# Prompt attention of a hybrid encoder step: POOL's split of the next pair's even head moved ahead of the scaling of the finished pair

## The chip, the cores and the metric

One core of a Trainium2 chip (trn2) runs the whole program. The time is device microseconds of one execution; three executions of the kernel before lie between 3499.94 and 3503.21 us, with a median of 3500.55 us.

## The reference, cut to what matters

The reference is one layer of a streaming encoder: a feed-forward part, a token mixer (a recurrent branch and an attention branch from one projection), and a second feed-forward part, for 1024 prompt tokens and 8 times 16 sample tokens. The change lies in the attention of the prompt, with 16 heads of 64 columns, everything in fp32:

```python
def fox_prompt(q, k, v, logf):
    ft = jnp.swapaxes(jnp.cumsum(logf, axis=1), 1, 2)
    for blk in range(s_len // Q_BLOCK):
        s = jnp.einsum('bqhd,bkhd->bhqk', q[:, q0:q1], k[:, :q1]) * HEAD_DIM ** -0.5
        s = s + ft[:, :, q0:q1, None] - ft[:, :, None, :q1]
        p = jax.nn.softmax(jnp.where(mask, s, -jnp.inf), axis=-1)
        outs.append(jnp.einsum('bhqk,bkhd->bqhd', p, v[:, :q1]))
```

## The kernel before, in words

The program is written by hand for the five engines, each with its own list of instructions, tied by semaphores. It runs stage after stage; the attention of the prompt is one stage among some ten.

To keep fp32 accuracy with the fast fp32 form of TensorE, every operand is split in two: a high part (ACT copies it into a rounded type) and a low part (POOL or DVE subtracts the high part from the original). Products are then summed from high and low parts.

The 16 heads are handled as 8 pairs, pair `i` holding the even head `2i` and the odd head `2i+1`. A pair has 16 steps, `k` = 0 to 15: `k` below 8 is the even head, from 8 the odd one, each step one block of 128 queries. Pairs 1 to 6 are a loop, pairs 0 and 7 stand outside it. The engines work on a pair like this:

- **TensorE** (`att_tensor`) runs the scores two steps ahead of the rest (L1965 to L1967), then transposes the probabilities (L1977) and multiplies by the values (L1996). The scores of an even head start in step 14 of the pair before, those of an odd head in step 6. They wait for `pa_split`, which says that the head's operands are split (L1958).
- **ACT** (`att_scalar`) takes the exponential of each block (L2042), copies the transposed probabilities out as high parts (L2059), and in between splits the next head's keys and queries: `split_head_hi`, L2029 and L2030, for the odd head of this pair after step 1, for the even head of the next pair after step 9. It waits for the keys and queries to have landed (L2027). ACT works in order, so exponentials of later steps stand behind that wait.
- **DVE** (`att_vector`) takes row maxima (L2163), the low parts of the probabilities (L2173), copies finished output blocks out of PSUM (L2182), and takes the inverse of a head's row sums (L2188).
- **POOL** (`att_gpsimd`) does `split_head_lo` (L2079 `k_lo`, L2082 `q_hl`, which sets `pa_split`), `split_values` (L2091, L2093), `add_low` (L2100: the two halves of a head's output are added) and `pair` (L2106 scales the finished pair by the inverse sums, L2123 and L2125 split it into high and low part for the output projection).
- **SP** (`att_sync`) issues every load of the stage, in one fixed order.

There is one buffer of raw keys `kf` and one of raw queries `qf`; a new head is loaded into them only when both parts of the one before have been split. There is also one buffer `lw` in which a pair's output is put together, and one `rb` for the inverse sums, which go out to DRAM (L1911) and come back spread over partitions (L1919). `move_low` (L1926) moves one half of a head's output into `lw` by DMA, and so waits until the pair before has left it (L1924). In SP's order `move_low` stands ahead of the next head's loads:

```python
        def move_low(i, hh):
            eng.wait_ge(sem("pair_split"), i + 1)
            eng.wait_ge(sem("pa_o"), i * 8 + 4 * hh + 4 + 2)
            eng.dma_start(lw[rows, :], ou[hh][other, :])
...
                if not (first and hh == 0):
                    store_inverse(*prev)
                    move_low(*prev)
                if not last:
                    keys_values(i, hh, 2)
                if not (first and hh == 0):
                    load_inverse(*prev)
```

Here `prev` is the head finished last: in the half `hh` = 1 of pair `i` it is head `2i`, and `keys_values(i, 1, 2)` loads head `2i+3`, the odd head of the next pair, after a wait for `pa_split` of head `2i+2` (L1902), with four DMAs (L1890 and L1891, twice) and one for the values (L1884).

Of the kernel before, what the change touches and what calls it, by code (L numbers as in the profile page):

```python
# [58 lines left out]
def program(nc, ctx, a, o):  # L59
# [5 lines left out]
    def sem(name):  # L65
        if name not in S:
            S[name] = ctx.enter_context(nc.semaphore(name))
        return S[name]
# [2007 lines left out]
    def split_head_lo(eng, hd, hh):  # L2076

        eng.wait_ge(sem("pa_hi"), hd + 1)
        eng.tensor_tensor(k_lo[hh][:], kf[:], k_hi[hh][:].bitcast(F32), ALU.subtract).then_inc(sem("pa_k_lo"), 1)  # L2079
        eng.wait_ge(sem("pa_k_lo"), hd + 1)  # L2080
        low = slice(64, 128)
        eng.tensor_tensor(q_hl[hh][low, :], qf[low, :], q_hl[hh][low, :].bitcast(F32), ALU.subtract).then_inc(sem("pa_split"), 1)  # L2082
        eng.wait_ge(sem("pa_split"), hd + 2)

    def split_values(eng, i, hd, hh, first=False):

        main, rest = slice(64 * hh, 64 * hh + 64), slice(64 - 64 * hh, 128 - 64 * hh)
        eng.wait_ge(sem(f"vh_loaded{hh}"), i * 16 + 16)
        if not first:
            eng.wait_ge(sem("pa_vl"), hd * 4 - 4)  # L2090
        eng.tensor_tensor(vs_[hh][:, :, main], vh[hh][:], ones[:, 0:HD].unsqueeze(1).to_broadcast([128, TP // 128, HD]), ALU.mult).then_inc(sem("v_split"), 1)  # L2091
        eng.wait_ge(sem("v_split"), 2 * hd + 1)
        eng.tensor_tensor(vs_[hh][:, :, rest], vh[hh][:], vs_[hh][:, :, main].bitcast(F32), ALU.subtract).then_inc(sem("v_split"), 1)  # L2093

    def add_low(eng, i, hh):

        hd = i * 2 + hh
        rows = slice(64 * hh, 64 * hh + 64)
        eng.wait_ge(sem(f"lw_loaded{hh}"), i * 16 + 16)
        return eng.tensor_tensor(lw[rows, :], ou[hh][rows, :], lw[rows, :], ALU.add).then_inc(sem("pair_added"), 1)  # L2100

    def scale_pair(eng, i):

        eng.wait_ge(sem("pair_added"), i * 2 + 2)
        eng.wait_ge(sem("rb_loaded"), i * 32 + 32)
        eng.tensor_tensor(lw[:], lw[:], rb[:], ALU.mult).then_inc(sem("pair_scaled"), 1)  # L2106
        eng.wait_ge(sem("pair_scaled"), i + 2)

    def att_gpsimd(eng):
        eng.sem_inc(sem("pair_scaled"), 1)  # L2110
        eng.sem_inc(sem("pair_split"), 1)
        eng.sem_inc(sem("pa_split"), 1)
        split_head_lo(eng, 0, 0)
        split_values(eng, 0, 0, 0, first=True)
        eng.wait_ge(sem("a_hi"), NC + 1)
        eng.wait_ge(sem("v_split"), 2)
        eng.tensor_tensor(acts_lo[:, :, TP:T], att_s[:], acts_hi[:, :, TP:T].bitcast(F32), ALU.subtract).then_inc(sem("a_lo"), 1)

        def pair(i):
            scale_pair(eng, i)  # L2120
            hi = acts_hi[:, ds(i, 1), 0:TP].rearrange("p o t -> p (o t)")
            lo = acts_lo[:, ds(i, 1), 0:TP].rearrange("p o t -> p (o t)")
            eng.tensor_copy(hi, lw[:]).then_inc(sem("pair_hi"), 1)  # L2123
            eng.wait_ge(sem("pair_hi"), i + 1)
            eng.tensor_tensor(lo, lw[:], hi.bitcast(F32), ALU.subtract).then_inc(sem("pair_split"), 1)  # L2125

        def body(i, first=False, last=False):
            split_head_lo(eng, i * 2 + 1, 1)
            split_values(eng, i, i * 2 + 1, 1, first=first)
            if not first:  # L2130
                eng.wait_ge(sem("v_split"), i * 4 + 4)
                add_low(eng, i - 1, 1)
                pair(i - 1)
                eng.wait_ge(sem("pair_split"), i + 1)
            if not last:
                split_head_lo(eng, i * 2 + 2, 0)
                split_values(eng, i + 1, i * 2 + 2, 0)
            if not last:
                eng.wait_ge(sem("v_split"), i * 4 + 6)
            add_low(eng, i, 0)  # L2140
            if not last:
                eng.wait_ge(sem("pair_added"), i * 2 + 1)
        body(0, first=True)
        with eng.Fori(1, PAIRS - 1) as i:
            body(i)
        body(PAIRS - 1, last=True)

    def att_vector(eng):
# [325 lines left out]
```

## Time and profile before

| | us |
|---|---|
| median of three runs | 3500.55 |
| lowest and highest | 3499.94, 3503.21 |
| the profiled execution's own time | 3506.55 |
| its span in the trace | 3504.7 |
| PE busy in the span | 3322.5 (95%) |
| DVE, ACT, POOL busy | 1263.6 (36%), 967.3 (28%), 829.6 (24%) |

The profiled execution is one of its own, 6.00 us above the median of the others; durations below come from it. Shares of the whole span are averages over stages with different limits, so the stage is read by itself: it lies between about 2065 and 2390 us from the span's start.

### The profile page before, as it was taken

How to read it: one execution, taken by the hardware profiler on the slowest of the kernel's cores; microseconds unless marked ns; L12 is line 12 of the kernel's file. 1: busy time of each engine (PE TensorE's matmuls, PEld its weight loads, DVE VectorE, ACT ScalarE, POOL GpSimd, SP SyncE). 2: the span in 40 equal slices, each digit the busy share in tenths (PEclk: the TensorE clock that was granted, in tenths of full speed). 3: DMA queues.
4: the chain of work that ended last, by engine and by line, in shares of the span. 5: the costliest groups of instructions: out<-in, count | busy, mean ns of one | idle time of the engine just before them, and what ended most of it. 6: DMA issues, size and time to landing. Idle time of an engine off the chain costs nothing.

```text
span 3504.7 us, 53147 instructions
## 1 busy us (share of the span) xinstructions
PE 3322.5 (95%) x20719; PEld 3152.0 (90%) x20719; DVE 1263.6 (36%) x2485; ACT 967.3 (28%) x1455; POOL 829.6 (24%) x401
## 2 busy tenths in 40 slices
PE   5999999999989999999999987888999999999997
PEld 3999999999979999998877986778989999999996
DVE  5322222222376255242222236663334222332225
ACT  3111111111143333234343336762122111111112
POOL 1222222222201121111110235662113222322220
PEclk7999999999999999999999999999999999999998
DMA  6223222221122231247767646555111111111101
GB/s 208 90 89 103 89 90 96 85 95 36 37 80 74 77 105 57 90 149 240 251 237 249 226 109 116 116 111 200 59 36 55 41 36 36 45 39 48 48 12 55
DMA packets 270692, 351.66 MB, mean 100 GB/s; under 512 B 56701, under 2 KB 206645, under 8 KB 270322
## 3 DMA queue, kind: packets, MB, share of 16 engines
q1 hardware_dynamic: 244146, 316.87, 29.7%
q10 hardware_dynamic: 26432, 33.18, 2.6%
q8 instruction: 83, 1.36, 0.2%
q14 instruction: 31, 0.25, 0.0%
HBM read 297.74 MB, written 48.07 MB: 99 GB/s over the span
## 4 chain that ended last, share of the span: by engine, by line
PE 85%; DVE 4%; POOL 4%; issue 3%; DMA 2%; ACT 2%; SPq 0%; ACTq 0%; POOLq 0%; DVEq 0%
PE psum L296 25%; PE psum L300 25%; PE psum L299 25%; PE psum L1505 1%; PE psum L479 1%; PE psum L1552 1%; DVE h_f L682 1%; PE psum L1519 1%; PE psum L1154 1%; POOL k_lo L2079 1%; POOL q_hl L2082 1%; PE psum L1977 1%; PE psum L1996 1%; DVE psum L677 1%; ACT acts_hi L723 1%
## 5 line engine op out<-in xcount | busy, mean ns | idle before, releaser
L296 PE MATMUL psum<-acts_hi,w_hi 128*128 128x384 f32 x4032 | 1393.6, 346 | 45.7 <-DVE past_rows L333 23.5
L300 PE MATMUL psum<-acts_hi,w_lo 128*128 128x384 f32 x4032 | 1360.3, 337 | 0.0
L299 PE MATMUL psum<-acts_lo,w_hi 128*128 128x384 f32 x4032 | 1359.6, 337 | 0.0
L296 PEld LDWEIGHTS psum<-acts_hi,w_hi 128*128 128x128 f32 x4032 | 762.1, 189 | 83.6 <-issue 58.6
L286 POOL TENSOR_TENSOR w_lo<-w_raw,w_hi 128x2048 fp32r<-128x2048 f32 x105 | 485.9, 4635 | 1302.5 <-ACT w_hi L280 1302.5
L299 PEld LDWEIGHTS psum<-acts_lo,w_hi 128*128 128x128 f32 x4032 | 762.6, 189 | 3.3
L300 PEld LDWEIGHTS psum<-acts_hi,w_lo 128*128 128x128 f32 x4032 | 761.5, 189 | 0.0
L960 DVE TENSOR_TENSOR u_f<-psum,gated 128x384 f32<-128x384 f32 x132 | 73.6, 557 | 1044.9 <-ACT gated L906 1044.9
L993 DVE SCALAR_TENSOR_TENSOR x<-psum,mods,x 128x384 f32<-128x384 f32 (+1 forms) x552 | 314.7, 570 | 190.5 <-PE psum L300 190.5
L280 ACT ACTIVATE w_hi<-w_raw 128x2048 fp32r<-128x2048 f32 x106 | 200.4, 1909 | 598.3 <-PE psum L296 562.4
L929 POOL TENSOR_TENSOR u_lo<-u_f,u_hi 128x384 fp32r<-128x384 f32 x132 | 134.2, 1016 | 939.6 <-ACT u_hi L908 939.6
L296 PE MATMUL psum<-u_hi,w_hi 128*128 128x384 f32 x1056 | 355.3, 336 | 0.0
L300 PE MATMUL psum<-u_hi,w_lo 128*128 128x384 f32 x1056 | 354.9, 336 | 0.0
L299 PE MATMUL psum<-u_lo,w_hi 128*128 128x384 f32 x1056 | 354.7, 336 | 0.0
L906 ACT ACTIVATE gated<-psum 128x384 f32<-128x384 f32 x132 | 64.8, 491 | 913.2 <-PE psum L300 913.2
L296 PEld LDWEIGHTS psum<-u_hi,w_hi 128*128 128x128 f32 x1056 | 198.5, 188 | 0.3
L299 PEld LDWEIGHTS psum<-u_lo,w_hi 128*128 128x128 f32 x1056 | 198.5, 188 | 0.3
L300 PEld LDWEIGHTS psum<-u_hi,w_lo 128*128 128x128 f32 x1056 | 198.5, 188 | 0.0
L1719 DVE COPY kTs<-psum 128x512 f32<-128x512 f32 x64 | 44.3, 692 | 249.9 <-PE psum L1505 249.9
L1977 PE MATMUL psum<-ident,pr 128*128 128x128 f32 x576 | 98.9, 299 | 29.1 <-DVE w_lo L2173 17.3
L2173 DVE TENSOR_TENSOR w_lo<-psum,w_hi 128x512 fp32r<-128x512 f32 (+1 forms) x192 | 101.0, 553 | 47.6 <-ACT w_hi L2059 44.7
L1965 PE MATMUL psum<-k_hi,q_hl 128*128 128x512 f32 (+1 forms) x192 | 75.3, 392 | 39.1 <-POOL q_hl L2082 34.9
(243 smaller groups left out, 2941.8 us busy)
## 6 DMA issues: line engine op xcount, KB each, us to landing
w_raw<-in_ffn_w SPq DMA_DIRECT2D x66, 1024.0 KB, 5.3
kc<-in_cache_k SPq DMA_DIRECT2D x32, 1024.0 KB, 6.6
vc<-in_cache_v SPq DMA_DIRECT2D x16, 2048.0 KB, 7.8
w_raw<-in_w_ada SPq DMA_DIRECT2D x28, 1024.0 KB, 5.0
w_raw<-in_w_in SPq DMA_DIRECT2D x28, 1024.0 KB, 5.4
sp<-sample_bias SPq DMA_DIRECT2D x128, 65.0 KB, 2.4
ada_w<-in_w_ada SPq DMA_DIRECT2D x4, 2048.0 KB, 15.3
w_raw<-in_w_ada_f SPq DMA_DIRECT2D x8, 1024.0 KB, 5.5
```

What stands on the lines that cost most here:

```text
L280: eng.activation(w_hi[st][:], w_raw[raw][:], ACT.Copy).then_inc(sem("w_hi_done"), 1)
L286: eng.tensor_tensor(w_lo[st][:], w_raw[raw][:], w_hi[st][:].bitcast(F32), ALU.subtract).then_inc(sem("w_lo_done"), 1)
L296: pass1 = eng.matmul(out, whi, ahi, start=first, stop=False)
L299: eng.matmul(out, whi, alo, start=False, stop=False)
L300: return eng.matmul(out, wlo, ahi, start=False, stop=last)
L906: eng.activation(gated[n % 2][:], ps[2 * (n % 2)][:, 0:CH], ACT.Silu).then_inc(sem("gated_ready"), 1)
L929: eng.tensor_tensor(u_lo[:, t, tokens_of(c)], u_f[n % 2][:], u_hi[:, t, tokens_of(c)].bitcast(F32), ALU.subtract).then_inc(sem("u_lo_done" ...
L960: eng.tensor_tensor(u_f[n % 2][:], ps[2 * (n % 2) + 1][:, 0:CH], gated[n % 2][:], ALU.mult).then_inc(sem("u_free"), 1)
L993: last = eng.scalar_tensor_tensor(xt[:, d, t0:t0 + cp], bank[:, 0:cp], mods[:, gate, d, 0:1], xt[:, d, t0:t0 + cp], ALU.mult, ALU.add)
L1965: eng.matmul(out, lhs, k_hi[hh][:, c0:c1], start=True, stop=False)
L1977: last = eng.transpose(ps[bank_of(k, n)][:, 128 * (kb - k0):128 * (kb - k0) + 128], pr[k % 4][:, 128 * kb:128 * kb + 128], ident[:])
L2173: eng.tensor_tensor(pT_lo[q % 2][:, k0:k1, cols_], ps[bank_of(k, n)][:, 0:128 * (k1 - k0)].rearrange("p (k n) -> p k n", n=128), pT_hi[q % ...
```

## The change: the order of POOL's work within a pair

In POOL's list for pair `i`, `pair(i - 1)` (scale the finished pair, split it) and the wait behind it move from ahead of the split of head `2i+2` to behind it. A wait on POOL's own `add_low` takes the place where `pair` stood. Pairs 0 and 7 issue what they issued before, in the same order, since the first has no finished pair and the last has no next head; the order differs in pairs 1 to 6.

```diff
             if not first:
                 eng.wait_ge(sem("v_split"), i * 4 + 4)
                 add_low(eng, i - 1, 1)
-                pair(i - 1)
-                eng.wait_ge(sem("pair_split"), i + 1)
+                eng.wait_ge(sem("pair_added"), i * 2)
             if not last:
                 split_head_lo(eng, i * 2 + 2, 0)
                 split_values(eng, i + 1, i * 2 + 2, 0)
-            if not last:
                 eng.wait_ge(sem("v_split"), i * 4 + 6)
+            if not first:
+                pair(i - 1)
+                eng.wait_ge(sem("pair_split"), i + 1)
             add_low(eng, i, 0)
             if not last:
                 eng.wait_ge(sem("pair_added"), i * 2 + 1)
```

## Rows read from the trace of the kernel before

**Rows 1.** Busy time by stretch: the attention stage; then three stretches of equal work.

```profile
2055.00:2390.00 335.00, 264.48 (x1799) 241.77 (x1798) 213.78 (x659) 219.28 (x481) 188.91 (x97) 0.92 0.55 109
...
2199.01:2205.64 6.63, 5.72 (x47) 5.32 (x47) 5.40 (x20) 4.98 (x14) 3.75 (x3) 1.00 0.78 153
2221.01:2227.86 6.85, 6.85 (x45) 6.73 (x46) 4.14 (x16) 3.42 (x10) 4.97 (x3) 0.77 0.84 177
2181.54:2189.30 7.76, 7.76 (x46) 7.62 (x46) 4.27 (x16) 3.47 (x10) 4.95 (x3) 0.68 0.91 186
```

**Rows 2.** Waits of the stage: engine, line <- releaser: total us, times, longest.

```profile
POOL lw L2106 <- DMA rb<-prompt_inverse: 44.5, 7, 10.2
...
PE psum L1965 <- POOL q_hl L2082: 34.9, 6, 9.5
...
ACT k_hi L2029 <- DMA qf<-q_t: 6.3, 4, 3.4
```

**Rows 3.** POOL in order of time, pair 3, with idle time ahead in brackets.

```profile
2192.66 2.39 POOL L2079 TENSOR_TENSOR k_lo<-kf,k_hi 128x1024 fp32r<-128x1024 f32 x1 [5.89 <-ACT q_hl L2030]
...
2201.54 2.38 POOL L2100 TENSOR_TENSOR lw<-ou,lw 64x1024 f32<-64x1024 f32 x1 [1.08 <-DMA lw<-ou]
2209.84 2.41 POOL L2106 TENSOR_TENSOR lw<-lw,rb 128x1024 f32<-128x1024 f32 x1 [5.92 <-DMA rb<-prompt_inverse]
...
2213.62 2.41 POOL L2125 TENSOR_TENSOR acts_lo<-lw,acts_hi 128x1024 f32 x1 [0.17 <-POOL acts_hi L2123]
2216.11 2.35 POOL L2079 TENSOR_TENSOR k_lo<-kf,k_hi 128x1024 fp32r<-128x1024 f32 x1
2218.54 2.34 POOL L2082 TENSOR_TENSOR q_hl<-qf,q_hl 64x1024 fp32r<-64x1024 f32 x1
...
2222.51 1.29 POOL L2093 TENSOR_TENSOR vs<-vh,vs 128x512 fp32r<-128x512 f32 x1
```

**Rows 4.** ACT's head splits in order of time: heads 4, 7, 8, 9, 13, 14, 15.

```profile
2123.55 1.05 ACT L2030 ACTIVATE q_hl<-qf 128x1024 fp32r<-128x1024 f32 x1
...
2191.54 1.05 ACT L2030 ACTIVATE q_hl<-qf 128x1024 fp32r<-128x1024 f32 x1
...
2207.27 1.06 ACT L2029 ACTIVATE k_hi<-kf 128x1024 fp32r<-128x1024 f32 x1 [0.25 <-DMA qf<-q_t]
2208.24 1.04 ACT L2030 ACTIVATE q_hl<-qf 128x1024 fp32r<-128x1024 f32 x1
...
2230.10 1.05 ACT L2030 ACTIVATE q_hl<-qf 128x1024 fp32r<-128x1024 f32 x1
...
2310.55 1.05 ACT L2030 ACTIVATE q_hl<-qf 128x1024 fp32r<-128x1024 f32 x1
...
2327.02 1.04 ACT L2030 ACTIVATE q_hl<-qf 128x1024 fp32r<-128x1024 f32 x1
...
2349.13 1.05 ACT L2030 ACTIVATE q_hl<-qf 128x1024 fp32r<-128x1024 f32 x1
```

**Rows 5.** SP's own waits in the stage, in the form of rows 2.

```profile
SPq L1925 <- POOL acts_lo L2125: 52.6, 5, 13.3
SPq L1890 <- POOL q_hl L2082: 52.4, 14, 11.1
```

**Rows 6.** SP's DMA issues in order of time, pair 3.

```profile
2194.61 0.50 SPq L1926 DMA_DIRECT2D lw<-ou  x1
2197.70 0.51 SPq L1890 DMA_DIRECT2D kf<-k_t  x1
...
2216.15 0.50 SPq L1926 DMA_DIRECT2D lw<-ou  x1
2221.05 0.49 SPq L1890 DMA_DIRECT2D kf<-k_t  x1
...
2222.91 0.55 SPq L1891 DMA_DIRECT2D qf<-q_t  x1
```

**Rows 7.** Landing of the two query loads issued from 2221 to 2224 us.

```profile
DMA to landing us min/median/max: 4.2/4.8/5.4
```

## The prediction

> **What bounds the kernel now.** TensorE is busy for 95% of the whole span, but the change touches one stage only, so I first read the busy times of that stage. There PE works 264 of 335 us, at a mean granted clock of 0.92, and POOL 189 us [rows 1]: no engine is full, so order and waits set the time. The list of waits comes next: PE stood 34.9 us in six waits for `q_hl`, POOL's low part of an even head, and POOL itself stood 44.5 us for `rb`, the inverse sums on their way back from DRAM [rows 2]. POOL's instructions in order of time join the two: it adds at 2201.54, stands 5.92 us for `rb`, scales and splits the finished pair from 2209.84 to 2216.03, and only then splits the next even head, until 2220.88 [rows 3]. ACT had its part of that head ready at 2209.28 [rows 4]. So the even head's split waits 6.8 us behind work that TensorE does not need.
>
> I then ask what starts when that wait is gone, in the waits of SP's queue: five times, 52.6 us in all, SP stood at the move into `lw` for the end of the pair's split, and fourteen times, 52.4 us, at the next key load for a head's split [rows 5]. The loads of the next odd head stand behind both.
>
> **Two marks carry the sum.** A is the end of ACT's split of an even head, B that of the next odd head. From A of pair 1 (2124.60, head 4) to B of pair 7 (2350.18, head 15) six stretches A to B and five B to A take 225.58 us [rows 4]. In pair 3 A to B is 2209.28 to 2231.15, 21.87 us [rows 4]. Only what lies between these marks is moved; the order of pairs 0 and 7 stays.
>
> **POOL after the change.** At A it is idle: its add ended at 2203.92, 5.4 us earlier [rows 3]. The new wait on that add costs nothing under this cover; without it, at most the 0.17 us that POOL lost between two dependent instructions [rows 3]. The even split starts 0.07 us after A, as the odd one did after its ACT part (2192.59 to 2192.66) [rows 3, 4], and takes 4.8 us [rows 3]: done at A+4.9 instead of A+11.6. The values follow (2220.88 to 2223.80, 2.9 us) until A+7.8. Then the pair, 6.2 us plus 0.1 for its wait: A+14.1. `rb` has long landed, at about A+0.6 in pair 3 [rows 3, 4]. PE's six stalls for an even head are 34.9 / 6 = 5.8 us in the mean [rows 2], and the head comes 6.7 us sooner here, so I take them as gone.
>
> **What is late next.** Behind the pair waits `add_low` of the even head, and SP. The move to `lw` left 0.12 us after the pair's end (2216.03 to 2216.15) [rows 3, 6], so it now leaves at A+14.2 instead of A+6.9; it takes 0.5 us of issue, and I put the first key load 0.2 us behind, at A+14.9. Before, it went at 2221.05, A+11.8 [rows 4, 6]. So the odd head's four loads go 3.1 us later in an ordinary pair, although the split that they formerly waited for is done 6.7 us earlier. ACT then stands at L2027, and with it the exponentials behind it.
>
> How long do they take, from first issue to ACT's start? Call it L. With no move close ahead, the last of four issues starts 1.86 us after the first (2221.05 to 2222.91), and the slower landing was 5.4 us: 7.3 us [rows 6, 7]. For an even head, with a move 3.1 us ahead on the queue, it was 2197.70 to 2207.27, 9.6 us [rows 4, 6]. I take 8.0: the queue is empty again as in the first case, but a move as large as a load goes directly ahead, and I add the spacing of two issues, 1.86 / 3 = 0.6 us. The ends 7.3 and 9.6 stay for the range.
>
> The Trainium skill, "DMA: Bandwidth & Descriptors", section "Anatomy of one DMA", says that a wait on a semaphore happens on the issuing sequencer and not in the DMA engines: the trace's SP waits [rows 5] agree. The same section gives about 2.0 us plus bytes over 436 GB/s for one DMA (fitted there on another issuing path); for the move and four loads of 256 KB, the last issued 1.86 us after the first, an estimate of L by it is 4.5 us, and the sum would be 10 us below before; the rows' 7.3 us for four such loads speak against it.
>
> ACT's own two copies take 2.0 us (2207.27 to 2209.28) [rows 4]. A to B becomes 14.9 + 8.0 + 0.1 + 2.0 = 25.0 us. The move lands inside it: with the 6.9 us of 2194.61 to 2201.54 [rows 3, 6] and 2.4 us of add, POOL is free at A+23.5, before B.
>
> **B to A.** The even head's loads were already late in places (ACT stood for `qf` 6.3 us in four waits of the stage [rows 2]). They now have more room, because the store of the inverse sums leaves longer before them. I take the undisturbed 16.5 us of 2311.60 to 2328.06 [rows 4], and 18.1 as the worse end, with a mean wait of 6.3 / 4 = 1.6 us still in each. The PE stall moves from before A to B into the stretch after B. Equal work took 6.63 us at full clock, 6.85 and 7.76 us after a stall, at mean clocks of 0.77 and 0.68 [rows 1], so between 0.2 and 1.1 us; I take 0.7, six times, though ACT may hide part of it.
>
> **Sum:** 6 x 25.0 + 5 x 16.5 + 6 x 0.7 = 236.7 us against 225.58: 11 us more. The 3506.55 of the profiled execution become 3517.7; since that execution lies 6.0 us above the median of its kernel, I forecast 3512 for the median. The ends: L at 7.3 and clock at 0.2 take off 7.2, giving +4; L at 9.6 and 1.1 add 12, giving +23; late even loads add up to 5 x 1.6 = 8 to that.
>
> **Rivals.**
> - *Faster: SP is not held.* If the odd loads really left with the split, at about A+5.1, L of 8.0 would bring B to A+15.2, and the engines' own work, 16.5 us a half, would set both halves: 11 x 16.5 = 181.5, 44 us less, 3456. It is decided at L1924: it needs SP past that wait by A+11.8. For it: PE's 34.9 us and the 44.5 us of `rb` do vanish from the path. Against it: L1924 asks for the pair's split, stands ahead of the loads in SP's fixed order, and was waited on [rows 5].
> - *The loads land faster than I think.* A to B is then 17.0 + L, and with the other terms kept the sum equals 225.58 at L = 6.1. The quickest landing, 4.2 us behind 1.86, gives L = 6.1, and 3500; with the clock at 0.2 as well 3497. For it: the queue is otherwise empty. Against it: the move directly ahead. The estimate by the page of the Trainium skill above would lie further that way; four loads of 1 MB took 7.3 us here [rows 6, 7].
> - *Crowded queue.* L stays at 9.6 and the even loads remain late: +30, 3530. For it: every even load behind a move. Against it: there the store of the inverse sums was on the queue as well.
> - *The change does not do what it says:* the even split gains nothing because ACT's part comes last. Then 3500; the 6.8 us between A and the split in pair 3 speak against it.
>
> **How the numbers follow.** A measurement of this kernel can tell about 0.2%, 7 us, from no change. My forecast has 0.64, the fast landing 0.15, the crowded queue 0.10, the free SP 0.06, no effect 0.05. Faster by over 0.2%: the free SP, and 0.04 of the fast landing, 0.10. Within: the rest of the fast landing, no effect and the low end of the forecast, 0.20. Slower: 0.70. A range of 3500 to 3527 holds the forecast with its ends and most of the fast landing, about 0.8.
>
> **What would show it.** Right: PE no longer waits for `q_hl` before L1965; the move waits longer at L1925; ACT waits some 8 us for `qf` before the `k_hi` of heads 5 to 15, odd ones only, six times; A to B about 25 us in all six pairs, that one among them whose `rb` came 10.2 us late [rows 2], where it should be a gain. Wrong: first odd loads at A+5, ACT without idle time before L2029, or the stage shorter.

## The result, and the profile after

The changed kernel takes 3520.32 us (median of five executions, 3517.54 to 3532.5) against 3503.21 us for the kernel before, timed beside it: a ratio of 1.0057, with a 95% interval of 1.004 to 1.0074. It is slower by 14 to 26 us. One of the five executions before was disturbed (3747.3 us) and is left out of the ratio. Among the five are the three quoted above, whose median was 3500.55 us.

The profiled execution is the longest of the five, 3532.5 us. Its span is 26 us longer than before, but 9.4 us of that lie ahead of the stage: ACT ends the split of head 0 at 2023.16 us instead of 2013.77, and in the profiles of the experiments below, which change nothing there, that mark lies anywhere from 2011 to 2021. This execution had a lower granted clock there: 0.90, 0.95 and 0.95 in the first three stretches of 500 us, against 0.96, 0.99 and 1.00 in the profile before, for the same instructions. From A of pair 1 to B of pair 7, the marks of the prediction, it is 2135.33 to 2375.68, 240.35 us against 225.58: 14.8 us more. That stretch is what the rest compares.

The waits of the stage after, in the form of [rows 2]:

```profile
POOL k_lo L2079 <- ACT q_hl L2030: 93.3, 15, 11.0
PE psum L1977 <- ACT pr L2042: 59.1, 17, 8.7
ACT k_hi L2029 <- DMA qf<-q_t: 55.3, 11, 8.5
...
POOL lw L2106 <- DMA rb<-prompt_inverse: 1.4, 1, 1.4
```

PE's line for `q_hl` (34.9 us before) is gone, and POOL's 44.5 us for `rb` are 1.4. In their place ACT stands 55.3 us for the queries, 49.7 of them in six waits of 8.2 to 8.5 us ahead of the odd heads, and PE 59.1 us for ACT. SP's own waits, which answer to [rows 5]:

```profile
SPq L1925 <- POOL acts_lo L2125: 101.1, 6, 17.3
...
SPq L1890 <- POOL q_hl L2082: 27.1, 8, 10.9
```

The wait for the end of the pair has doubled from 52.6 us, and the one for a head's split has halved from 52.4: the split is early now, but SP is not there to see it. One pair shows how. POOL in pair 3, where A is 2221.52:

```profile
2221.66 2.39 POOL L2079 TENSOR_TENSOR k_lo<-kf,k_hi 128x1024 fp32r<-128x1024 f32 x1 [5.50 <-ACT q_hl L2030]
2224.13 2.38 POOL L2082 TENSOR_TENSOR q_hl<-qf,q_hl 64x1024 fp32r<-64x1024 f32 x1
...
2229.72 2.40 POOL L2106 TENSOR_TENSOR lw<-lw,rb 128x1024 f32<-128x1024 f32 x1 [0.25 <-POOL vs L2093]
...
2233.50 2.43 POOL L2125 TENSOR_TENSOR acts_lo<-lw,acts_hi 128x1024 f32 x1 [0.17 <-POOL acts_hi L2123]
2239.24 2.33 POOL L2100 TENSOR_TENSOR lw<-ou,lw 64x1024 f32<-64x1024 f32 x1 [3.31 <-DMA lw<-ou]
```

The even split ends at 2226.51, A+5.0; the pair at 2235.93, A+14.4. SP after that, with the store of the odd head's inverses and the next even loads:

```profile
2236.05 0.50 SPq L1926 DMA_DIRECT2D lw<-ou  x1
2236.81 0.49 SPq L1890 DMA_DIRECT2D kf<-k_t  x1
...
2241.85 0.40 SPq L1911 DMA_DIRECT2D prompt_inverse<-srec  x1
2248.28 0.50 SPq L1926 DMA_DIRECT2D lw<-ou  x1
2251.33 0.51 SPq L1890 DMA_DIRECT2D kf<-k_t  x1
```

The odd loads leave at A+15.3, 10.3 us after the split that they need. ACT, in order:

```profile
2220.47 1.05 ACT L2030 ACTIVATE q_hl<-qf 128x1024 fp32r<-128x1024 f32 x1
2244.25 1.06 ACT L2029 ACTIVATE k_hi<-kf 128x1024 fp32r<-128x1024 f32 x1 [8.16 <-DMA qf<-q_t]
2245.21 1.04 ACT L2030 ACTIVATE q_hl<-qf 128x1024 fp32r<-128x1024 f32 x1
2262.43 1.06 ACT L2029 ACTIVATE k_hi<-kf 128x1024 fp32r<-128x1024 f32 x1
2263.40 1.04 ACT L2030 ACTIVATE q_hl<-qf 128x1024 fp32r<-128x1024 f32 x1
```

ACT stands 8.16 us before `k_hi` of the odd head; B is 2246.25, A+24.7. TensorE behind it loses more than it lost before:

```profile
2247.08 1.11 PE L1977 MATMUL psum<-ident,pr 128*128 128x128 f32 x4 [8.39 <-ACT pr L2042]
```

In the kernel before, where A of this pair is 2209.28 and B 2231.15, its wait was this one:

```profile
2221.01 0.47 PE L1965 MATMUL psum<-k_hi,q_hl 128*128 128x128 f32 x1 [5.05 <-POOL q_hl L2082]
```

A wait of PE for POOL, 5.8 us in the mean and six times, became one of 8.4 to 8.7 us for ACT. It used to end some 10 us ahead of B (2221.01); now it ends 0.8 us behind B, so that what follows it falls into B to A.

### The profile page after: what moved, and what is told of

It is laid out like the page before. It is cut to its first block, busy times and chain, and to the rows that moved or that the text cites. A ratio compares the mean times of both kernels' runs of the same rounds, so it can differ in the third digit from the quotient of the medians.

```text
span 3530.7 us, 53141 instructions
## 1 busy us (share of the span) xinstructions
PE 3327.6 (94%) x20719; PEld 3153.4 (89%) x20719; DVE 1265.2 (36%) x2485; ACT 968.7 (27%) x1455; POOL 830.1 (24%) x401
## 4 chain that ended last, share of the span: by engine, by line
PE 83%; DMA 4%; DVE 4%; POOL 3%; ACT 2%; issue 2%; SPq 1%; ACTq 0%; POOLq 0%; DVEq 0%
PE psum L296 25%; PE psum L300 25%; PE psum L299 25%; DMA qf<-q_t 3%; PE psum L1505 1%; PE psum L479 1%; PE psum L1552 1%; DVE h_f L682 1%; PE psum L1519 1%; PE psum L1154 1%; POOL q_hl L2082 1%; POOL k_lo L2079 1%; DVE psum L677 1%; PE psum L486 1%; ACT acts_hi L723 1%
## 5 line engine op out<-in xcount | busy, mean ns | idle before, releaser
L1977 PE MATMUL psum<-ident,pr 128*128 128x128 f32 x576 | 97.4, 297 | 80.1 <-ACT pr L2042 59.1
L1977 PEld LDWEIGHTS psum<-ident,pr 128*128 128x128 f32 x576 | 66.6, 150 | 93.2 <-issue 55.0
```

The costliest lines, as they stand in the source:

```text
L1977: last = eng.transpose(ps[bank_of(k, n)][:, 128 * (kb - k0):128 * (kb - k0) + 128], pr[k % 4][:, 128 * kb:128 * kb + 128], ident[:])
```

## The experiments

All but the last column of this table comes from ACT's rows at L2030 (the line moves a little with the edits), as in [rows 4]: the mean of the six stretches A to B, of the five B to A, and their sum, which runs from A of pair 1 to B of pair 7. The last column is the median time; the kernel before, timed beside each group of runs, had medians of 3502.97 to 3503.69 us.

| kernel | A to B | B to A | sum | time, us |
|---|---|---|---|---|
| before | 23.2 | 17.2 | 225.6 | 3503.21 |
| changed | 24.9 | 18.2 | 240.4 | 3520.32 |
| e1: loads first | 17.9 | 18.9 | 202.0 | 3487.64 |
| e2: before, loads first | 22.6 | 18.1 | 226.2 | 3507.23 |
| e3: values last | 21.8 | 18.5 | 223.1 | 3505.16 |
| e5: TensorE kept busy | 25.0 | 18.4 | 241.9 | 3525.75 |
| e6: loads first, values last | 18.0 | 20.1 | 208.6 | 3491.13 |
| e7: plain store | 24.8 | 17.6 | 236.6 | 3505.47 |
| e8: e5 and e7 | 24.9 | 16.3 | 231.0 | 3508.22 |
| e9: before, plain store | 21.5 | 16.3 | 210.7 | 3478.31 |
| e10: before, store fast | 21.3 | 16.3 | 209.7 | 3481.04 |
| e11: e1, store fast | 16.5 | 20.0 | 198.6 | 3482.13 |
| e13: e6, store fast | 16.5 | 16.6 | 181.8 | 3453.52 |

The theory after the result, called Q: the odd loads are late because in SP's order they stand behind the move into `lw`, and that waits for the pair. Rivals: the move crowds the loads on the DMA queue (D), or POOL is what is late (P).

### e1: the odd loads ahead of the move

```diff
                     store_inverse(*prev)
-                    move_low(*prev)
+                    if hh == 0 or last:
+                        move_low(*prev)
                 if not last:
                     keys_values(i, hh, 2)
+                if hh == 1 and not last:
+                    move_low(*prev)
```

> The changed kernel, but in SP's order the loads of the next odd head stand ahead of the move of the even head's half into lw (odd half of pairs 0 to 6). A is the end of ACT's split of an even head, B of the next odd head. Theory Q (the loads stand behind the move, which waits for the pair): first odd load at A+5.1 instead of A+15.2, landing after 7.3 to 8 us, ACT waits under 1 us for it, A to B falls from 25.0 to 15.5 to 17 us, the engines' own work becomes the bound; about 60 us less than the changed kernel, 3455 to 3475. Rival D (the loads are slow because the move is on the DMA queue with them): only 0.5 us a pair is saved, 3515 to 3519. Rival P (POOL is the one that is late, by its add behind the move): ACT's wait goes, but PE then waits for the odd head's q_hl; 10 to 20 us less than the changed kernel.

Measured: 3487.64 us, 0.9957 of before (0.9943 to 0.9971), 33 us less than the changed kernel. A to B fell from 24.9 to 17.9 us, so Q holds and D falls: nothing but the place in SP's order was changed, and the gain is far above the 5 us that D allows at most. But the size was missed, 33 us of the 60, and P has its share. A to B stays above the 15.5 to 17 us of Q because ACT still stands up to 1.4 us for the odd loads, which e11 takes away; the larger part lies behind B. POOL at the odd split of a pair with B at 2219.36:

```profile
2219.39 2.37 POOL L2103 TENSOR_TENSOR lw<-ou,lw 64x1024 f32<-64x1024 f32 x1 [3.64 <-DMA lw<-ou]
2222.26 2.41 POOL L2082 TENSOR_TENSOR k_lo<-kf,k_hi 128x1024 fp32r<-128x1024 f32 x1 [0.50 <-POOL lw L2103]
```

(L2103 and L2082 are L2100 and L2079 of the kernel before.) The odd split begins 2.9 us after B here, 2.9 to 4.2 us in the six pairs, because POOL first waits for the moved half of the even head; B to A grows to 18.9 us.

### e2: the same edit of SP's order on the kernel before

> The kernel before, with the same change of SP's order alone. Theory Q: the loads have to wait for the even head's split at A+11.6 either way, so they go at most 0.1 us sooner and land 0 to 0.6 us sooner, while the move goes some 7 us later; no gain: 3498 to 3510, PE still waits about 35 us for q_hl of even heads. Rival D: up to 4 us less. If SP's order alone were the gain of e1, this one would be near 3460 too.

Measured: 3507.23 us, 1.0011 of before (1.0001 to 1.002); the sum is 226.2 us. Alone, SP's order is worth nothing: there the loads wait for the even split in either order, and PE still waits for the splits as long as before:

```profile
PE psum L1968 <- POOL q_hl L2085: 34.8, 10, 5.6
```

Six of these ten waits, 29.1 us, are for even heads (34.9 before), and the other four, 5.7 us, for odd ones, whose split now stands behind the later add. So the gain of e1 takes both, the early split and a free way to the loads behind it.

### e3: less of POOL's work ahead of the pair's end

```diff
             if not last:
                 split_head_lo(eng, i * 2 + 2, 0)
-                split_values(eng, i + 1, i * 2 + 2, 0)
-                eng.wait_ge(sem("v_split"), i * 4 + 6)
             if not first:
                 pair(i - 1)
                 eng.wait_ge(sem("pair_split"), i + 1)
+            if not last:
+                split_values(eng, i + 1, i * 2 + 2, 0)
+                eng.wait_ge(sem("v_split"), i * 4 + 6)
```

> The changed kernel, with POOL's split of the even head's values put behind the pair (2.9 us of POOL's work less between A and the pair's end). Theory Q: the move and with it the odd loads go 2.9 us sooner, A+12.3, A to B falls from 25.0 to 22.1 us in six pairs: 17 us less than the changed kernel, about 3503. Rival D: no change, 3520, since what is on the queue together is the same.

Measured: 3505.16 us, and A to B 21.8 us, 2.9 to 3.2 us less in each of six pairs. The 2.9 us taken from between A and the pair's end come off A to B. With that the loss of the change is gone, and no more than that (1.0005 of before, 0.9994 to 1.0015).

### e5, e7, e8: why B to A grew as well

B to A was forecast at 16.5 us plus 0.7 and came out at 18.2. Two things are to be seen in it. The busy times by stretch after B of 2246.25, with the granted clock, the DMA share and GB/s last:

```profile
2241.00:2245.00 4.00, 0.00 (x0) 0.00 (x0) 0.00 (x0) 0.75 (x1) 0.57 (x1) 0.76 1.14 224
2245.00:2249.00 4.00, 1.92 (x8) 1.83 (x9) 1.64 (x4) 3.74 (x8) 2.60 (x2) 0.50 0.64 143
2249.00:2253.00 4.00, 4.00 (x17) 3.71 (x16) 2.92 (x9) 2.81 (x6) 3.66 (x3) 0.50 0.44 70
2253.00:2257.00 4.00, 3.48 (x28) 3.20 (x28) 2.51 (x9) 2.65 (x6) 2.03 (x2) 0.96 0.43 52
2257.00:2261.00 4.00, 3.76 (x31) 3.51 (x31) 3.63 (x12) 2.63 (x9) 1.44 (x1) 1.00 1.02 224
```

After its 8.4 us of waiting, TensorE is granted 0.50, that is 1.2 GHz, until 2253. And from 2249 to 2257 the queue moves 52 to 70 GB/s, though the even loads are on it from 2251.33, against 224 before and after. The suspect is the store of the inverse sums, issued at 2241.85 behind the odd head's other loads. Three runs take the two apart.

e5 keeps TensorE busy during ACT's wait:

```diff
+                if k == 3 and not first:
+                    eng.wait_ge(sem("pa_l"), units_of(i, k)[0][0] - 1 + 2)
+                    for _ in range(30):
+                        eng.matmul(ps[bank_of(k, 0)][:, 0:512], ident_r[:], k_hi[0][:, 0:512], start=True, stop=True)
                 turn(i, k)
```

> The changed kernel, with 30 matmuls of 128x512 on TensorE ahead of the transposes of step 3 in pairs 1 to 7, into a bank that those transposes fill next; their results are not used. They fill about 6.5 of the 8.4 us for which PE waits behind ACT. Theory C (the 1.5 to 2 us that B to A grew by are the half clock after that wait): the granted clock after B stays near 1.00, B to A falls from 18.3 to 16.5 to 17 us, 7 to 10 us less, against up to 6.5 us more in pair 1, which has no such wait: 3512 to 3518. Rival R (the growth is the backlog of ACT and DVE after the wait): B to A stays at 18 us or more and the time is 3 to 7 us longer than the changed kernel.

Measured: 3525.75 us, B to A 18.4 us: these are R's numbers, and theory C falls as it stood, for the clock was full (1.00 in every 4 us from 2237 to 2253, after B of the pair below) and B to A no shorter. But R's reason does not hold either: the engines' work did shrink. ACT in a pair with B at 2236.83:

```profile
2253.23 1.06 ACT L2033 ACTIVATE k_hi<-kf 128x1024 fp32r<-128x1024 f32 x1 [1.81 <-DMA qf<-q_t]
```

ACT reached this point at 2251.42, 14.6 us after B, where the changed kernel needed 16.2 (2246.25 to 2262.43). That is 1.6 us sooner in this pair and 0.85 in the mean of the five. But what the clock gave back was taken by waits, of 0.4 to 1.8 us in the five pairs and for `qf` in four of them.

e7 leaves TensorE as it was, and stores the inverse sums as they lie, 8 values of a partition together. The scaling does not follow the new order here, so this kernel, like e8 and e9, serves to time the store and nothing more:

```diff
-            eng.dma_start(rec_dram[ds(hd, 1), :].rearrange("o (q p) -> p (o q)", p=128), srec[:, hh, :], allow_slow_non_contiguous=True).then_inc(sem("rec_stored"), 16)
+            eng.dma_start(rec_dram[ds(hd, 1), :].rearrange("o (p q) -> p (o q)", p=128), srec[:, hh, :], allow_slow_non_contiguous=True).then_inc(sem("rec_stored"), 16)
```

> The changed kernel, with the inverse sums stored as 128 pieces of 32 bytes instead of 1024 of 4 bytes. They lie in another order then, so the finished pairs are scaled by other rows' inverses. Theory Q: the odd loads still wait for the pair, A to B stays at 24.5 to 25 us; the even loads land some 3 us sooner, but the half clock after B still costs 1.7 us, so B to A only falls from 18.2 to 17.7 to 18.2: 3515 to 3520. Rival S (the even loads behind the store are the growth of B to A): B to A 16.5 to 17, 3508 to 3513.

Measured: B to A 17.0 to 18.1 us, 17.6 in the mean, within or a little under Q's 17.7 to 18.2 and above S; A to B unchanged at 24.8. No even head waits for `qf` any more. The time, 3505.47 us, lies below both ranges, 15 us under the changed kernel, of which the stretch between the marks holds only 3.8. The rest is at the end of the stage, told under e9.

e8 does both:

> e5 and e7 together: TensorE kept busy ahead of step 3, and the store in 128 pieces. If clock and store each hide the other, B to A falls to 16.4 to 16.8 us here though neither of the two alone brings it down: 8 to 10 us less than e5, 3514 to 3518. If one of them alone were the cause, it would have shown in e5 or e7 and nothing is added here.

Measured: B to A 16.33 or 16.34 us in all five pairs, the engines' own pace, and 3508.22 us, 17.5 less than e5 and below the 3514 that were expected at least: 10.9 of them lie between the marks, where 8 to 10 were expected, and the rest at the end of the stage, as in e7. ACT in one of them:

```profile
2195.19 1.04 ACT L2034 ACTIVATE q_hl<-qf 128x1024 fp32r<-128x1024 f32 x1
2210.57 1.05 ACT L2033 ACTIVATE k_hi<-kf 128x1024 fp32r<-128x1024 f32 x1
2211.52 1.05 ACT L2034 ACTIVATE q_hl<-qf 128x1024 fp32r<-128x1024 f32 x1
```

No wait for `qf` is left ahead of the even heads. So half clock and store each hid the other: either taken away alone brings B to A to 18.4 or 17.6, both together to 16.3. With the loads in time the half clock is worth 1.3 us a pair (e7 against e8), at full clock the store 2.1 (e5 against e8), and both together no more than 1.9 (the changed kernel against e8).

### e9: the store on the kernel before

The same edit as e7, on the kernel before.

> The kernel before, with the same store in 128 pieces (its finished pairs are scaled by other rows' inverses too). If the wait for rb is what held the even split there, rb now lands about 3 us sooner, at A-2 to A-2.5, the pair ends at A+4, the even split at A+8.8, the odd loads leave at A+9: A to B falls from 23.2 to 19 to 20 us, PE's wait for q_hl from 35 to 10 to 18 us, 18 to 25 us less than before: 3478 to 3486. If rb's lateness has another cause than the store (its place behind the even loads): 3495 to 3504.

Measured: 3478.31 us, 0.9924 of before (0.9907 to 0.9941), 25 us less, at the low end of what was expected, with another make-up. Between the marks 15 us are gone: A to B is 21.5 rather than 19 to 20, and PE still waits more than thought:

```profile
POOL lw L2106 <- DMA rb<-prompt_inverse: 28.9, 6, 6.0
...
PE psum L1965 <- POOL q_hl L2082: 20.7, 6, 4.7
```

So the store was part of `rb`'s lateness. Its place behind the even loads is probably the other part, but no run moves it. The rest is gone from the end of the stage: from B of pair 7 to the end of the program the profile is 12 us shorter. The chain of waits of the kernel before had the last store there:

```profile
2378.10 10.16 DMA prompt_inverse<-srec
```

In e9's chain it is no longer found; the last move follows TensorE's and DVE's work directly:

```profile
2372.91 2.98 DMA lw<-ou
```

### e6, e10, e11, e13: towards a better kernel

e6 joins e1 and e3, to send the move sooner:

> e1 and e3 together: the changed kernel with the odd loads ahead of the move in SP's order, and POOL's split of the even values behind the pair. In e1 the odd split began 3.1 us after B, behind the add, which waits for the move. Theory P2 (that is what bounds e1): the pair ends at A+11.3 instead of A+14.2, the move and the add 2.9 us sooner, the odd split starts within 0.5 us of B, PE no longer waits for q_hl; mark to mark 202 falls to 188 to 195 us, 3473 to 3482. Rival V: the even values come too late for TensorE, which then waits for them: no gain over e1, 3485 to 3490.

Measured: 3491.13 us, 3.5 us more than e1. P2 falls, and V's number came, within 1.2 us, without V's reason: TensorE has no wait for the values in the list of waits. The move did leave sooner, and arrived later. A is 2203.29:

```profile
2214.81 0.50 SPq L1926 DMA_DIRECT2D lw<-ou  x1
```

```profile
2222.51 2.38 POOL L2103 TENSOR_TENSOR lw<-ou,lw 64x1024 f32<-64x1024 f32 x1 [4.87 <-DMA lw<-ou]
```

It took 7.7 us, where in e1 it took 3.5 (2215.87 to 2219.39), for it now lay close behind the odd loads, and these behind a store: the queue moved 11 GB/s from 2209 to 2212, when the first of them had left at 2208.46. That the store was the larger part is shown by e13.

e10 makes the plain store usable: the scaling reads `rb` in the stored order.

```diff
-        eng.tensor_tensor(lw[:], lw[:], rb[:], ALU.mult).then_inc(sem("pair_scaled"), 1)
+        lw_ = lw[:].rearrange("r (q p) -> r q p", p=128)
+        eng.tensor_tensor(lw_, lw_, rb[:].rearrange("r (p q) -> r q p", p=128), ALU.mult).then_inc(sem("pair_scaled"), 1)
```

> The kernel before, with the inverse sums stored as 128 pieces of 32 bytes, and the scaling (L2106) reading them in that order, 8 elements apart, so that every row meets its own inverse. If the strided read costs POOL nothing: as e9, 3474 to 3484. If a strided element costs POOL twice the time, 2.4 us more a pair between A and the odd loads: 14 us more than e9, 3488 to 3496.

Measured: 3481.04 us, 0.9929 of before (0.9913 to 0.9946), as forecast for a cheap read; it costs POOL 0.6 us (2.41 before):

```profile
2203.81 3.04 POOL L2107 TENSOR_TENSOR lw<-lw,rb 128x1024 f32<-128x1024 f32 x1 [4.23 <-DMA rb<-prompt_inverse]
```

> e1 (the changed kernel, odd loads ahead of the move) with the store and the read of e10. Theory: what held e1 at 202 us from mark to mark was the add, which waits for a move that crawls behind the store on the DMA queue, and the half clock is gone since ACT no longer stands; with the store gone each half is near the engines' own 16.3 us: 11 x 16.4 to 17.2 = 180 to 189 us, and some 10 us less at the end of the stage, where the last store is on the path: 3452 to 3466. If the move's own length behind the loads bounds it: 195 us and 3470 to 3475.

Measured: 3482.13 us; the forecast was missed. A to B reached 16.5 us, but B to A went to 20.0: POOL's add was still the bound, with the move leaving at A+15.1 (2198.07 to 2213.17) and A to B now too short to hide it.

```profile
2213.17 0.50 SPq L1926 DMA_DIRECT2D lw<-ou  x1
```

```profile
2216.38 2.39 POOL L2103 TENSOR_TENSOR lw<-ou,lw 64x1024 f32<-64x1024 f32 x1 [3.33 <-DMA lw<-ou]
```

The move took 3.2 us. It was not late because it crawled, it left too late.

> e6 (loads first, even values behind the pair) with the store and the read of e10. e6 lost to e1 because the move, sent sooner, sat behind the loads and the store on the DMA queue. If the store was the larger part, this one equals e11 within 3 us; if the loads ahead of the move were, it stays slower than e11 by 4 us or more, as e6 than e1.

Measured: 3453.52 us, 0.9855 of before (0.9837 to 0.9873): 49 us less than before and 67 less than the changed kernel, and 29 less than e11, a side that the expectation did not name. With the queue free, sending the move 3.0 us sooner (A+12.1 instead of A+15.1) is worth what it was not in e6. SP and POOL, with A at 2190.19 and B at 2206.65:

```profile
2202.28 0.50 SPq L1926 DMA_DIRECT2D lw<-ou  x1
```

```profile
2205.62 2.39 POOL L2103 TENSOR_TENSOR lw<-ou,lw 64x1024 f32<-64x1024 f32 x1 [0.51 <-DMA lw<-ou]
2208.50 2.38 POOL L2082 TENSOR_TENSOR k_lo<-kf,k_hi 128x1024 fp32r<-128x1024 f32 x1 [0.49 <-POOL lw L2103]
```

The move takes 3.3 us, the odd split starts 1.9 us after B, and PE's waits for a split are down to 1.8 us in the whole stage. The sum of 181.8 us is eleven times 16.5: the engines' own pace. The early split of this change is in e13; together with the loads ahead of the move, the values last and the fast store it comes to 28 us less than e10, which has the fast store alone. What the early split is worth by itself there is not shown: the kernel before with the fast store and the loads first, but without the early split, was not run. From e2, where that order alone gained nothing, one would expect the early split to carry most of the 28 us, but that is an argument and not a run.

## Why the prediction was right, and where it was off

The direction, the mechanism and the range held: 3512 was forecast, 3520 measured, 3500 to 3527 given.

- **POOL after the change.** Even split done at A+4.9, pair at A+14.1: measured 5.0 and 14.4. PE's six stalls for the even heads went, as said.
- **What is late next.** First odd load at A+14.9: measured 15.3, since the pair was 0.3 us later. L of 8.0: measured 7.4 in this pair, 2236.81 to 2244.25, and 7.4 to 7.8 in the six, so the move directly ahead cost less than the 0.6 us put down for it. The two misses nearly cancel, which is luck: A to B of 25.0, six times 150.0, measured 149.1. The loads' estimate by the page of the Trainium skill, 4.5 us, is not borne out.
- **The move lands inside.** Add done at A+23.5: measured 2241.57, A+20.1, before B, as said.
- **B to A** is the term that was mis-sized. Forecast were 5 x 16.5 + 6 x 0.7 = 86.7, of which 86.0 lie between the marks, since the sixth 0.7 falls behind the last B; measured 91.2, some 5 us more. Two steps failed. "They now have more room, because the store of the inverse sums leaves longer before them": it leaves 9.5 us before them instead of 7.8, but directly behind the odd head's loads, and by the rates of the queue it is still at work when they come. From their first issue to ACT's start it took 11.1 us (2251.33 to 2262.43) instead of 9.6. And the clock's 0.7 us a pair was taken from stretches after waits of about 5 us; after 8.4 us it is 1.3 where nothing hides it (e7 against e8). In this pair ACT came to the loads just as they landed, so neither cost shows as a wait. e5, e7 and e8 show that both costs were there, each hidden by the other.
- **The median.** Of the 8 us between 3512 and 3520, about 4 are the sum between the marks (14.8 instead of 11.1), and 2.7 come from the kernel before, whose median was 3503.21 in this comparison and 3500.55 in the forecast.
- **The rivals.** "SP is not held" did not happen, but e1 shows its size: with the loads freed, 33 us less than the changed kernel and 16 less than before. The rival had 44 less than before; the add that then bounds was not in its sum. "The loads land faster" and "the change does nothing" did not come. The crowded queue came for the even loads, as the range allowed.
- The pair whose `rb` came 10.2 us late gained, as said: 25.05 us instead of 27.09.

Left open: the 2 us or so between 14.8 in the marks and the 17 between the medians. The profile has 1.3 us more between head 0 and A of pair 1, where the order of the instructions is nearly all the old one; the runs do not show why, and the interval of the ratio is wider than that.

## What to carry to other kernels

Before an instruction is moved ahead on one engine, look up who waits for the one that it overtakes, and what stands behind that wait on its queue: here the overtaken work held a DMA in an in-order queue, and behind it the loads for which everything waits. A step that is early gains nothing until its consumer can take it. And when a run that takes away one of two suspected costs shows no change, take away both before either is cleared.

## What was not expected of the hardware

- The store of the inverse sums holds 4 KB. In 1024 pieces of 4 bytes the last one of the kernel before took 10.16 us, and in the changed kernel the whole queue moved 52 to 70 GB/s around such a store instead of 224. In 128 pieces of 32 bytes the last one of e13 landed in 1.4 us; the row below is of all sixteen. The Trainium skill, "DMA: Bandwidth & Descriptors", section "Specifications", gives 512 bytes as the least piece for the full rate; the runs agree in direction, and show how much a few KB can cost the loads behind them, 2.1 us a pair by e5 against e8.

```profile
DMA to landing us min/median/max: 1.4/4.1/5.2
```

- POOL multiplied 128x1024 with one operand read 8 elements apart in 3.0 us instead of 2.4 (e10: 3.04 against 2.41).
